# Decoding the picks of a product-key expert layer by compare-and-sum, in twos

## The diff under test

The number of each of the 256 candidates' experts is computed once per half (EXG = 128 x upper index + lower index, one instruction), and a pick's expert number is then read from it by one instruction: compare IOTA (0 to 255) with the pick's position, multiply by EXG, sum over the 256 into one column. That is one instruction per pick in place of eleven per sixteen picks. `pick_ids(b, lo)` does it for eight picks, and casts and signals each two. The first eight are decoded between the two rounds of `top16` on the candidates, the others behind the second round. POOL waits for its two picks' numbers, not for the half's. IOTA is made by POOL behind HR4. In the loop `choose(1)` advances from n = 1 on.

```diff
-C_ID, C_ONES, C_TOK, C_I16, NCST = 0, 128, 256, 288, 306
+C_ID, C_ONES, C_TOK, C_I16, C_I256, NCST = 0, 128, 256, 288, 304, 322
...
-        QS, EQ = carve(plain2, [(16, OWN), (2, 256)], 4592)
+        QS, IOTA, EXG, DUMP = carve(plain2, [(16, OWN), (256,), (2, 256), (4, 256)], 4592)
...
+            def pick_ids(b, lo):
+                first = half_picks * b + lo
+                t = tk(e.tensor_copy(PF[:, first:first + 8], POU[:, first:first + 8]))
+                e.wait_ge(s["tk"], t)
+                for i in range(first, first + 8):
+                    t = tk(e.scalar_tensor_tensor(DUMP[:, i % 4, :], IOTA, PF[:, i:i + 1], EXG[:, b, :], ALU.is_equal,
+                                                  ALU.mult, accum_out=EX[:, i:i + 1]))
+                    if i % BATCH == BATCH - 1:
+                        e.wait_ge(s["tk"], t)
+                        two_ = slice(i - BATCH + 1, i + 1)
+                        e.tensor_copy(IDU[:, two_], EX[:, two_]).then_inc(s["idx"], 1)
...
             def choose(b):
...
-                top16([(CAND[:, b, :], TS[:, b, :], POU[:, mine])])
-                e.tensor_tensor(GT[:, b, :], TS[:, b, :], ...)
-                yield
-                tk(e.tensor_single_scalar(JU[:, 0, mine].bitcast(U32), POU[:, mine], 4, ALU.logical_shift_right))
-                t = tk(e.tensor_single_scalar(JU[:, 1, mine].bitcast(U32), POU[:, mine], 15, ALU.bitwise_and))
-                t = tk(e.tensor_copy(JF[:, :, mine], JU[:, :, mine].bitcast(U32)))
-                for k in range(2):
-                    t = tk(e.tensor_tensor(grid(EQ[:, k, :]), cols(JF[:, k, mine], 16), rows(i16, 16), ALU.is_equal))
-                for k in range(2):
-                    tk(e.tensor_tensor(grid(EQ[:, k, :]), grid(EQ[:, k, :]), rows(IXF[:, 2 * b + k, :], 16), ALU.mult))
-                for k in range(2):
-                    t2 = tk(e.tensor_reduce(GE[:, k, mine], grid(EQ[:, k, :]), AX.X, ALU.add))
-                t = tk(e.scalar_tensor_tensor(EX[:, mine], GE[:, 0, mine], 128.0, GE[:, 1, mine], ALU.mult, ALU.add))
-                e.tensor_copy(IDU[:, mine], EX[:, mine]).then_inc(s["idx"], 1)
-                yield
+                t = tk(e.max(TS[:, b, 0:8], cand))
+                e.wait_ge(s["tk"], t2)
+                t3_ = tk(e.scalar_tensor_tensor(grid(EXG[:, b, :]), cols(IXF[:, 2 * b, :], 16), 128.0,
+                                                rows(IXF[:, 2 * b + 1, :], 16), ALU.mult, ALU.add))
+                e.wait_ge(s["tk"], t)
+                t = tk(e.max_index(POU[:, mine:mine + 8], TS[:, b, 0:8], cand))
+                e.wait_ge(s["tk"], t)
+                if b == 0:
+                    e.wait_ge(s["pads"], 11)
+                pick_ids(b, 0)
+                t = tk(e.match_replace(cand, TS[:, b, 0:8], cand, LOWEST))
+                e.wait_ge(s["tk"], t)
+                yield
+                t = tk(e.max(TS[:, b, 8:16], cand))
+                e.wait_ge(s["tk"], t)
+                t = tk(e.max_index(POU[:, mine + 8:mine + 16], TS[:, b, 8:16], cand))
+                e.wait_ge(s["tk"], t)
+                pick_ids(b, 8)
+                e.tensor_tensor(GT[:, b, :], TS[:, b, :], TS[:, b, 0:1].broadcast_to([128, 16]),
+                                ALU.subtract).then_inc(s["gate_v"], 1)
+                yield
...
-                if n > 1:
+                if n:
                     next(others, None)
...
+            e.tensor_tensor(IOTA.rearrange("p (a b) -> p a b", b=16), cols(i256, 16), rows(i16, 16),
+                            ALU.add).then_inc(s["pads"], 1)
...
             def gather_down(n):
-                e.wait_ge(s["idx"], BATCH * n // (PICKS // 2) + 1)
+                e.wait_ge(s["idx"], n + 1)
```

More of the change, by code:

```diff
@@ L240, in build @@
         GX, SG, GA, GP = carve(flat(X[:, :, :]), [(8, WIN), (8, WIN), (8, WIN), (8, WIN)])
-        (H2, HG, SQH, JF, JU, IX, IXF, VV, TS, PO, GE, GT, EX, ID, GS, HS, HID, HW, A, NRB) = carve(flat(X[:, :, :]), [
-            (8, OWN), (8, OWN), (8, OWN), (2, PICKS), (2, PICKS), (64,), (4, 16), (4, 16), (2, 16), (PICKS,), (2, PICKS),
+        (H2, HG, SQH, PF, IX, IXF, VV, TS, PO, GT, EX, ID, GS, HS, HID, HW, A, NRB) = carve(flat(X[:, :, :]), [
+            (8, OWN), (8, OWN), (8, OWN), (PICKS,), (64,), (4, 16), (4, 16), (2, 16), (PICKS,),
             (2, 16), (PICKS,), (PICKS,), (8,), (PICKS,), (PICKS,), (PICKS,), (2 * BATCH, OWN), (GROUPS, OWN)])
@@ L259, in build @@
         i16 = cst[:, C_I16:C_I16 + 16]
+        i256 = cst[:, C_I256:C_I256 + 16]
         one = small[:, 471:472]
@@ L1876, in top16 @@
                 e.wait_ge(s["tk"], max(last))
-            IXU, POU, JUU, IDU = (a.bitcast(U32) for a in (IX, PO, flat(JU), ID))
+            IXU, POU, IDU = (a.bitcast(U32) for a in (IX, PO, ID))
             half_picks = PICKS // 2
+            def pick_ids(b, lo):
[9 more added lines that the diff above has]
+                        e.tensor_copy(IDU[:, two_], EX[:, two_]).then_inc(s["idx"], 1)
             def choose(b):
@@ L1887, in choose @@
                 grid = lambda a: a.rearrange("p (a b) -> p a b", b=16)
-                t = tk(e.tensor_tensor(grid(CAND[:, b, :]), cols(VV[:, 2 * b, :], 16), rows(VV[:, 2 * b + 1, :], 16),
-                                       ALU.add))
-                tk(e.tensor_copy(flat(IXF[:, 2 * b:2 * b + 2, :]), IXU[:, 32 * b:32 * b + 32]))
+                cand, mine = CAND[:, b, :], half_picks * b
+                t = tk(e.tensor_tensor(grid(cand), cols(VV[:, 2 * b, :], 16), rows(VV[:, 2 * b + 1, :], 16), ALU.add))
@@ L1891, in choose @@
+                t2 = tk(e.tensor_copy(flat(IXF[:, 2 * b:2 * b + 2, :]), IXU[:, 32 * b:32 * b + 32]))
                 e.wait_ge(s["tk"], t)
-                mine = slice(half_picks * b, half_picks * b + half_picks)
-                top16([(CAND[:, b, :], TS[:, b, :], POU[:, mine])])
+                t = tk(e.max(TS[:, b, 0:8], cand))
+                e.wait_ge(s["tk"], t2)
+                t3_ = tk(e.scalar_tensor_tensor(grid(EXG[:, b, :]), cols(IXF[:, 2 * b, :], 16), 128.0,
+                                                rows(IXF[:, 2 * b + 1, :], 16), ALU.mult, ALU.add))
@@ L1895, in choose @@
+                e.wait_ge(s["tk"], t)
+                pick_ids(b, 8)
                 e.tensor_tensor(GT[:, b, :], TS[:, b, :], TS[:, b, 0:1].broadcast_to([128, 16]),
                                 ALU.subtract).then_inc(s["gate_v"], 1)
-                yield
-                tk(e.tensor_single_scalar(JU[:, 0, mine].bitcast(U32), POU[:, mine], 4, ALU.logical_shift_right))
-                t = tk(e.tensor_single_scalar(JU[:, 1, mine].bitcast(U32), POU[:, mine], 15, ALU.bitwise_and))
-                e.wait_ge(s["tk"], t)
@@ L1912, in choose @@
-                e.wait_ge(s["tk"], t2)
-                t = tk(e.scalar_tensor_tensor(EX[:, mine], GE[:, 0, mine], 128.0, GE[:, 1, mine], ALU.mult, ALU.add))
-                e.wait_ge(s["tk"], t)
-                e.tensor_copy(IDU[:, mine], EX[:, mine]).then_inc(s["idx"], 1)
                 yield
@@ L2164, in _constants @@
     c[:, C_I16:C_I16 + 16] = r[None, :16]
+    c[:, C_I256:C_I256 + 16] = 16 * r[None, :16]
     c[:, NCST - 2] = 1e-6
```

3 lines of the change are left out of this document (removed).

## What the kernel has to compute

```python
def peer_ffn(x, w_query, sub_keys_1, sub_keys_2, w_down, w_up):
    q1, q2 = jnp.split((x @ w_query).reshape(t, 8, 256), 2, axis=-1)
    s1 = jnp.einsum("thd,hkd->thk", q1, sub_keys_1)          # 128 scores
    s2 = jnp.einsum("thd,hkd->thk", q2, sub_keys_2)          # 128 scores
    v1, i1 = lax.top_k(s1, 16)
    v2, i2 = lax.top_k(s2, 16)
    cand     = v1[..., :, None] + v2[..., None, :]           # 16 x 16 sums
    cand_idx = i1[..., :, None] * 128 + i2[..., None, :]     # 16 x 16 expert numbers
    top_s, pos = lax.top_k(cand, 16)                         # of the 256
    expert_idx = take_along_axis(cand_idx, pos)
    gate = softmax(top_s)
    act = gelu(einsum("td,thkd->thk", x, w_down[expert_idx])) * gate
    return einsum("thk,thkd->td", act, w_up[expert_idx])
```

## Baseline

| | us |
|---|---|
| median of 3 runs | 617.53 |
| lowest and highest of them | 612.02 and 618.42 |
| the profiled execution | 611.58 |
| its span, slowest core (1) | 609.7 |
| spans of the 8 cores | 600.6 to 609.7 |
| VectorE busy in the span of core 1 | 348.8 (57%) |
| POOL busy | 115.0 (19%) |
| PE busy | 490.4 (80%) |

### One profiled run, no edit

One profiled execution on the slowest core, in us unless ns is written; L12 is line 12 of the kernel. 1 busy time (PEld: TensorE's weight loads), 2 busy tenths in 40 slices (PEclk: granted clock), 3 DMA queues, 4 the chain that ended last, 5 costly groups with the idle time before them and its releaser, 6 DMA issues.

```text
span 609.7 us, 8978 instructions; the slowest of 8 cores (600.6 to 609.7 us)
## 1 busy us (share of the span) xinstructions
PE 490.4 (80%) x3589; PEld 393.2 (64%) x3589; DVE 348.8 (57%) x613; ACT 260.0 (43%) x435; POOL 115.0 (19%) x115
## 2 busy tenths in 40 slices
PE   6999999999899999999999788988799244222224
PEld 2999877787599999999999625987564030000000
DVE  3785865554876555555555587787613539542352
ACT  4657745546645444444444615474621121020002
POOL 0100000000100000000000203775200377687100
PEclk9898999999999999999999979999969755555556
DMA  7855421224089899888896319665858299999950
GB/s 220 293 166 174 138 70 70 70 104 139 1 243 250 278 266 255 262 264 261 255 260 203 109 57 299 195 216 176 302 192 265 76 307 328 329 321 330 307 198 16
DMA packets 35467, 125.95 MB, mean 207 GB/s; under 512 B 4226, under 2 KB 5122, under 8 KB 35298
## 3 DMA queue, kind: packets, MB, share of 16 engines
q1 hardware_dynamic: 25778, 91.14, 48.2%
q0 software_dynamic: 9216, 33.56, 17.0%
q10 hardware_dynamic: 432, 0.69, 0.6%
HBM read 125.24 MB, written 0.13 MB: 206 GB/s over the span
## 4 chain that ended last, share of the span: by engine, by line
PE 61%; DMA 11%; issue 11%; DVE 8%; POOL 6%; ACT 2%; POOLq 0%; SPq 0%; DVEq 0%; ACTq 0%
PE ps L443 13%; PE ps L444 13%; PE ps L445 13%; DMA DEEP<-in_w_up,X 10%; PE ps L761 3%; POOL spare L2096 2%; POOL DEEP L2105 2%; PE ps L631 2%; DMA raw<-in_w_in 2%; DVE plain L1709 1%; DVE W L1439 1%; POOL DEEP L2096 1%; PE ps L600 1%; PE ps L598 1%; PE ps L617 1%
## 5 line engine op out<-in xcount | busy, mean ns | idle before, releaser
L1439 DVE TENSOR_TENSOR W<-raw,W 128x1024 fp32r<-128x1024 f32 x102 | 127.3, 1254 | 97.7 <-ACT W L1057 97.7
L1057 ACT ACTIVATE W<-raw 128x1024 fp32r<-128x1024 f32 x105 | 110.0, 1054 | 89.5 <-PE ps L445 67.1
L443 PE MATMUL ps<-XH,W 128*128 128x256 f32 (+1 forms) x360 | 103.9, 289 | 0.0
L444 PE MATMUL ps<-XL,W 128*128 128x256 f32 (+1 forms) x360 | 102.6, 285 | 0.0
L445 PE MATMUL ps<-XH,W 128*128 128x256 f32 (+1 forms) x360 | 102.1, 284 | 0.0
L443 PE MATMUL ps<-F1H,W 128*128 128x256 f32 x256 | 72.1, 282 | 0.0
L444 PE MATMUL ps<-F1L,W 128*128 128x256 f32 x256 | 71.9, 281 | 0.0
L445 PE MATMUL ps<-F1H,W 128*128 128x256 f32 x256 | 71.9, 281 | 0.0
L443 PEld LDWEIGHTS ps<-XH,W 128*128 128x128 f32 x360 | 68.4, 190 | 1.0 <-issue 0.5
L445 PEld LDWEIGHTS ps<-XH,W 128*128 128x128 f32 x360 | 68.7, 191 | 0.0
L444 PEld LDWEIGHTS ps<-XL,W 128*128 128x128 f32 x360 | 68.4, 190 | 0.5 <-issue 0.5
(11 more groups left out here) (345 smaller groups left out, 985.0 us busy)
## 6 DMA issues: line engine op xcount, KB each, us to landing
raw<-in_w_ff SPq DMA_DIRECT2D x64, 512.0 KB, 5.5
DEEP<-in_w_own SPq DMA_DIRECT2D x41, 512.0 KB, 7.5
raw<-in_w_in SPq DMA_DIRECT2D x17, 512.0 KB, 6.9
raw<-in_w_xb SPq DMA_DIRECT2D x12, 512.0 KB, 4.7
raw<-in_w_out SPq DMA_DIRECT2D x8, 512.0 KB, 3.3
raw<-in_w_own SPq DMA_DIRECT2D x8, 512.0 KB, 8.6
EARLY<-in_w_own SPq DMA_DIRECT2D x7, 512.0 KB, 6.4
spare<-in_w_own SPq DMA_DIRECT2D x6, 512.0 KB, 5.5
```

The costliest lines, as they stand in the source:

```text
L443: e.matmul(out, wh, xh, start=first, stop=False, skip_group_check=shared)
L444: e.matmul(out, wh, xl, start=False, stop=False, skip_group_check=shared)
L1057: e.activation(parts_at(u)[0], source(u), ACT.Copy).then_inc(s["hi"], 1)
L1439: e.tensor_tensor(low_, source(u), high_, ALU.subtract).then_inc(s["lo"], 1)
```

## Timing with the edit

Change in run time: -0.91%.

| | before | changed |
|---|---|---|
| median of 20 runs each, us | 617.39 | 610.24 |
| lowest to highest | 612.02 to 656.52 | 607.8 to 619.4 |
| ratio, 95% interval | | 0.9909, 0.9887 to 0.9932 |
| the profiled execution | 611.58 | 613.75 |

The account below looks back on a forecast made before the run. DMA was taken to set the pace from first gather to end, so the start counts: 3.1 us earlier less 0.1 for rounding, other terms 0, gives 617.5 - 3.0 = 614.5 us; own range 612.5 to 616.5, outer 608.5 to 620.5.

Parts of the forecast that it names:

- Within 1%: Whole kernel: a change of at most about 1% (6.2 us) either way, chance 0.79; faster by more 0.16, slower 0.05.
- my sum: VectorE, first pair of picks in half 0: two compare-and-sums take 0.86 us, part of 2.50 us to the first numbers.
- the sum for cores like 7: Second half, cores with late ScalarE: DMA dry some 6.5 us, about as before, so 3.1 us of gain kept.
- more than forecast: Rival, chance 0.15: in longer runs the earlier ninth pair closes core 7's 5 us dry stretch; gain 3 + 5, 609.5 us.
- The rival by which cores like 7 take the gain back: Chance 0.18: ScalarE's copy ends at a fixed time, DMA is dry earlier by what it started earlier; 617.5 us.
- Contention at the start: Rival, chance 0.07: first gathers stretched beside VectorE's decoding, 2.3 us lost, 0.8 kept; 616.7 us.
- The slower rival: Chance 0.08: 16 compare-and-sums before the fifth dot products make VectorE the second half's bound; plus 3.4 us, 620.9 us.
- 12.7 us of cover: Second half, core 1: issued gathers keep DMA busy until 535, against the fifth dot products at 522.3.

Follow-up runs that it names:

- wait_eight: The changed kernel, but POOL waits for the first eight picks' numbers before its first gather; no ratio, median 627.23 us against 627.85 for the kernel before.
- brake: The changed kernel, but POOL issues the fifth pair of down gathers only after ScalarE has copied the last transposes; ratio to the kernel before 0.9955 (0.9635 to 1.0275).

## Afterwards

### Why the prediction was right, and where it was off

The direction, the place and the outer range held; the size was short: 3.0 us forecast, 5.6 measured (4.2 to 7.0). That is outside the forecast's own 1 to 5 us, and the median of 610.24 is below its 612.5 to 616.5. "Within 1%" was the likeliest, and 0.9909 is just inside. The 3.1 us of the start are shown, as the first gather comes that much earlier on every core; the other 2.5 us are not traced to their cause.

Right, with the measured value behind each: the first numbers 2.50 us behind the maximum (2.50), the first gather 2.8 (2.79), a pair of picks 1.0 us (1.0), dot products from 11.3 us behind the maximum (11.4), gathers 1.21 apart beside the decoding (1.20 to 1.27 after each of the second to the sixth, then 1.47 and 1.89 after the next two, when the DMA share was 0.94 to 1.00), 118 us from first gather to last product on core 1 (118.1), DMA still at 1.0 until 535 there, and in the second half waits for slots in place of numbers (2.79 us on core 1; forecast 3.3).

Off in detail: compare-and-sums are 0.40 apart and not 0.35. The first two took 0.93 us up to the cast (481.75 to 482.68) where my sum has 0.86; the instructions around them took 0.07 less than I had given them, and so the total of 2.50 held by a bit of luck.

The step that was mis-sized is the sum for cores like 7: "Together some 6.5 us dry, about as many as before", so 3.1 us kept. For core 7 itself it is nearly right: 7.1 us dry before and 8.2 in the changed kernel, and 118.0 us from first gather to last product before, 117.2 now. I worked it out for one core, the latest of its trace, and took it for all of its die. For cores 4 and 6 it is wrong: with three shorter waits the queue never runs empty for long (core 4: 4.4 us lost before, 1.4 now), and the even cores of the late die take 4.5 us less, where I had 0. This is the place of the case that I had named "more than forecast" and given 0.15, but with the wrong ground for it: I looked at longer executions, and not at the other cores of the same trace. Their spans and rows stood there to be read. Nor did the 5 us of core 7's dry window close, as that case has it.

The rival by which cores like 7 take the gain back did not come: from the mark to the last product core 7 took 123.9 us before (5.9 + 118.0) and takes 120.0 now (2.8 + 117.2).

Contention at the start didn't happen; two gathers were stretched by 0.26 and 0.68 us. The Trainium skill says (SBUF — State Buffer, section Who interferes with whom) that a VectorE instruction with two SBUF inputs contends with a GpSimd instruction that reads SBUF, and that casts and copies can take the ports that the two engines share. The trace shows nothing of the kind for the first six gathers, issued beside compare-and-sums with both tensors in SBUF and beside casts: 0.93 to 1.00 us each (the very first 1.14, as before). The stretched ones stand beside a cast of 0.36 us and the first dot products. That is too few to say which excluded which.

The slower rival, VectorE as the bound of the second half, did not decide, but its mechanism is real: each 0.1 us more a piece was to cost 1.6 us on cores without cover. The doubled compare-and-sums, 0.40 us more a piece, cost 6.2 to 6.7 us on cores of the late die, like with like, where that gives 6.4, and nothing on the other die, where I had 12.7 us of cover.

How the 5.6 us divide is not settled. The traces give 3.1 us of start on all cores and, on the late die, 4.5 us of (2) on the even cores and 0.2 on the odd ones. The time is that of the slowest core, and in 16 of the 20 executions this was core 1, 5 or 7. Beyond the start the traces show nothing for core 1 and, in the mean of two traces each, 2.0 us more for core 5 and 2.3 less for core 7, little against their scatter. The late die's mean, 121.8 us before and 116.4 now, would fit the 5.6; but it is the slowest core and not the mean that counts. wait_eight fits: its late die takes 119.8 us in all, the changed kernel's 116.4 and the 3.0 us put back are 119.4. That the rest comes from the late die is thus argued, not shown.

### What to carry to other kernels

When a long saturated stretch of transfers ends a kernel, as here, its start is worth about its full time: send the first piece when it is ready, even by a dearer method, and let the rest be decoded under cover. Then look at all cores: the one that the profile shows in full may have cover that another lacks, and a change in the middle of the stretch is worth nothing on the one and its whole length on the other. Where an instruction waits for an engine that may be late, count what is queued behind it, here the slots of the gathers.

### What the runs showed of the hardware

With many gathers outstanding, ScalarE goes on late behind TensorE on one die. On core 7 of the changed kernel it stood 18.74 us for the copy of half 1's scores, whose matrix products are recorded as done at 498.2:

```profile
497.07 1.11 PE L991 MATMUL ps<-raw,plain 128*32 128x128 f32 x16 [1.26 <-issue]
515.71 0.38 ACT L1390 ACTIVATE plain<-ps 128x256 f32<-128x256 f32 x1 [18.74 <-remote]
```

"Remote" means that the trace has no releaser for the wait, so that it is TensorE's signal that came late is inferred from the program, in which the copy waits for these products alone. Holding the gathers back until that point removed the delay on every core (brake, one trace).

The die with the late ScalarE also lacks records in every trace: on its cores 3332 to 3599 landings of transfers are recorded, against 3968 to 3971 on the others. In brake one die lacks them too (3393 to 3533), and no core of it is late; so the loss of records does not bring the delay by itself. Whether the recording has a part in it, and so whether an execution that nobody records would be late at all, wasn't tried.

Core 1 takes 117.6 to 118.8 us for its gathers in six of the six traces in which its die is not the one that lacks records, where most other such cores take 109 to 113. In the two profiles shown one of its DMA engines works alone at the end: the share is 0.05 of 16 engines from 595 to 600 us before, and 0.06 in the changed kernel. Why is open.
